# Eight weight slots at eight distances from the activations

### What is the reference?

```python
h = x
h = h + stick_breaking_mixer(rmsnorm(h, sb_norm[0]), sb_w_qkv[0], sb_w_o[0])
h = h + swiglu_ffn(rmsnorm(h, ffn_norm[0]), ffn_w_gate_up[0], ffn_w_down[0])
h = h + chunked_gmlp_mixer(rmsnorm(h, gm_norm[0]), gm_w_in[0], ...)
h = h + swiglu_ffn(rmsnorm(h, ffn_norm[1]), ffn_w_gate_up[1], ffn_w_down[1])
return rmsnorm(h, final_norm)
```

### What does the change do?

`w_hi` and `w_lo` were two tensors with four slots each. Now one tensor `ring` holds eight slots that alternate between high and low, each shifted by its own number of bytes: 8, 64, 256 and 384 for the four high slots, 40, 96, 320 and 448 for the low ones. `W0`, the ring's address, is a multiple of 512 bytes away from `xT` and from the region that holds `hid_hi` and `hid_lo`. `Q` is 32, `CH` 512, `KP` 2, `RING` 4.

```diff
-        w_hi = sb("w_hi", [P, RING, KP, CH], f32r)
-        w_lo = sb("w_lo", [P, RING, KP, CH], f32r)
+        HI_AT, LO_AT = (8, 64, 256, 384), (40, 96, 320, 448)
+        WB = KP * CH * 4
+        ring = sb("ring", [P, (2 * RING * WB + CH) // 4])
+        W0 = nc.lookup_mloc(ring).addr
+        assert (W0 - nc.lookup_mloc(xT).addr) % CH == 0
+
+        def slot(name, n, at):
+            e = at % Q // 4
+            flat = nc.alloc_sbuf_tensor_at(name, [P, KP * CH + (8 if e else 0)], f32r, offset=W0 + n * WB + at // Q * Q)
+            return flat[:, e:e + KP * CH].rearrange("p (k n) -> p k n", k=KP)
+
+        w_hi = [slot(f"w_hi{i}", 2 * i, HI_AT[i]) for i in range(RING)]
+        w_lo = [slot(f"w_lo{i}", 2 * i + 1, LO_AT[i]) for i in range(RING)]
...
-        lead_in = sb("lead_in", [P, (nc.lookup_mloc(w_hi).addr - used_up_to) % CH // 4])
+        lead_in = sb("lead_in", [P, (W0 - used_up_to) % CH // 4])
...
-                nc.scalar.activation(w_hi[:, p % RING], raw[:, p % RING], ACT.Copy).then_inc(hi_ready, 1)
+                nc.scalar.activation(w_hi[p % RING][:, :], raw[:, p % RING], ACT.Copy).then_inc(hi_ready, 1)
...
-                        nc.tensor.matmul(dst, hi[:, kt, rs], w_hi[:, p % RING, k], start=(kt == 0), stop=False)
-                        nc.tensor.matmul(dst, hi[:, kt, rs], w_lo[:, p % RING, k], start=False, stop=False)
-                        last = nc.tensor.matmul(dst, lo[:, kt, rs], w_hi[:, p % RING, k], start=False,
+                        nc.tensor.matmul(dst, hi[:, kt, rs], w_hi[p % RING][:, k], start=(kt == 0), stop=False)
+                        nc.tensor.matmul(dst, hi[:, kt, rs], w_lo[p % RING][:, k], start=False, stop=False)
+                        last = nc.tensor.matmul(dst, lo[:, kt, rs], w_hi[p % RING][:, k], start=False,
                                                 stop=(kt == K - 1))
```

More of the change, by code:

```diff
@@ L98, in hybrid_trunk @@
         used_up_to = nc.lookup_mloc(moments).addr + 32
-        lead_in = sb("lead_in", [P, (nc.lookup_mloc(w_hi).addr - used_up_to) % CH // 4])
+        lead_in = sb("lead_in", [P, (W0 - used_up_to) % CH // 4])
         region = sb("region", [P, 2 * KF * S])
         R0 = nc.lookup_mloc(region).addr
-        assert (R0 - nc.lookup_mloc(w_hi).addr) % CH == 0
+        assert (R0 - W0) % CH == 0
         HB = KF * S * 4
@@ L419, in _ @@
             act.wait_ge(w0_half_loaded, 16)
-            nc.scalar.activation(w_hi[:, 0, 0:KP // 2], raw[:, 0, 0:KP // 2], ACT.Copy).then_inc(w0_half_hi, 1)
+            nc.scalar.activation(w_hi[0][:, 0:KP // 2], raw[:, 0, 0:KP // 2], ACT.Copy).then_inc(w0_half_hi, 1)
             act.wait_ge(raw_loaded[0], 16)
-            nc.scalar.activation(w_hi[:, 0, KP // 2:KP], raw[:, 0, KP // 2:KP], ACT.Copy).then_inc(hi_ready, 1)
+            nc.scalar.activation(w_hi[0][:, KP // 2:KP], raw[:, 0, KP // 2:KP], ACT.Copy).then_inc(hi_ready, 1)
             x_pair_gained(1, 2)
@@ L610, in split @@
                 dve.wait_ge(hi_ready, base + it * per + p + 1)
-                nc.vector.tensor_tensor(w_lo[:, p % RING], raw[:, p % RING], w_hi[:, p % RING].bitcast(f32),
+                nc.vector.tensor_tensor(w_lo[p % RING][:, :], raw[:, p % RING], w_hi[p % RING][:, :].bitcast(f32),
                                         ALU.subtract).then_inc(lo_ready, 1)
@@ L721, in _ @@
             dve.wait_ge(w0_half_hi, 1)
-            nc.vector.tensor_tensor(w_lo[:, 0, 0:KP // 2], raw[:, 0, 0:KP // 2], w_hi[:, 0, 0:KP // 2].bitcast(f32),
+            nc.vector.tensor_tensor(w_lo[0][:, 0:KP // 2], raw[:, 0, 0:KP // 2], w_hi[0][:, 0:KP // 2].bitcast(f32),
                                     ALU.subtract).then_inc(w0_half_lo, 1)
             dve.wait_ge(hi_ready, 1)
-            nc.vector.tensor_tensor(w_lo[:, 0, KP // 2:KP], raw[:, 0, KP // 2:KP],
-                                    w_hi[:, 0, KP // 2:KP].bitcast(f32), ALU.subtract).then_inc(lo_ready, 1)
+            nc.vector.tensor_tensor(w_lo[0][:, KP // 2:KP], raw[:, 0, KP // 2:KP],
+                                    w_hi[0][:, KP // 2:KP].bitcast(f32), ALU.subtract).then_inc(lo_ready, 1)
             x_pair_low(1)
@@ L1267, in _ @@
                             kt = (t - PF) * KP + k
-                            nc.tensor.matmul(dst, hid_hi[:, kt, rs], w_hi[:, t % RING, k], start=False, stop=False)
-                            nc.tensor.matmul(dst, hid_hi[:, kt, rs], w_lo[:, t % RING, k], start=False, stop=False)
-                            last = nc.tensor.matmul(dst, hid_lo[:, kt, rs], w_hi[:, t % RING, k], start=False,
+                            nc.tensor.matmul(dst, hid_hi[:, kt, rs], w_hi[t % RING][:, k], start=False, stop=False)
+                            nc.tensor.matmul(dst, hid_hi[:, kt, rs], w_lo[t % RING][:, k], start=False, stop=False)
+                            last = nc.tensor.matmul(dst, hid_lo[:, kt, rs], w_hi[t % RING][:, k], start=False,
                                                     stop=(kt == KF - 1))
```

### What did one profiled run look like?

One profiled execution on the slowest core, in us unless ns is written; L12 is line 12 of the kernel. 1 busy time (PEld: TensorE's weight loads), 2 busy tenths in 40 slices (PEclk: granted clock), 3 DMA queues, 4 the chain that ended last, 5 costly groups with the idle time before them and its releaser, 6 DMA issues.

```text
span 2120.7 us, 27389 instructions
## 1 busy us (share of the span) xinstructions
PE 2107.0 (99%) x9513; PEld 1747.9 (82%) x9513; DVE 1329.0 (63%) x1582; ACT 971.2 (46%) x1106; POOL 15.9 (1%) x29
## 2 busy tenths in 40 slices
PE   9999999999999999999999999999999999999998
PEld 7888888888888888888888888888888888888886
DVE  6787786566666676644445565556666676664444
ACT  6555555544444444444345444554444444444443
POOL 1000000000000000000000000000000000000000
PEclk9999999999999999999999999999999999999999
DMA  7555555566666666555656665566666666665554
GB/s 262 186 168 169 179 176 169 178 200 191 195 193 193 192 194 192 194 189 179 208 189 199 185 203 176 187 186 193 193 193 192 193 192 193 189 198 194 194 193 144
DMA packets 207130, 402.47 MB, mean 190 GB/s; under 512 B 12304, under 2 KB 12896, under 8 KB 206688
## 3 DMA queue, kind: packets, MB, share of 16 engines
q1 hardware_dynamic: 206352, 398.51, 60.5%
q0 software_dynamic: 688, 3.18, 0.4%
q10 hardware_dynamic: 32, 0.01, 0.0%
HBM read 399.55 MB, written 2.10 MB: 189 GB/s over the span
## 4 chain that ended last, share of the span: by engine, by line
PE 99%; DMA 0%; DVE 0%; issue 0%; ACT 0%; SPq 0%; POOLq 0%; POOL 0%; DVEq 0%; ACTq 0%
PE acc L1003 32%; PE acc L1005 32%; PE acc L1004 32%; PE tp L1013 1%; PE tp L1227 0%; DMA h<-in_x 0%; PE tp L1063 0%; PE tp L1053 0%; PE tp L1076 0%; PE tp L1054 0%; PE tp L1055 0%; PE tp L1077 0%; PE tp L1075 0%; PE acc L1270 0%; PE acc L1268 0%
## 5 line engine op out<-in xcount | busy, mean ns | idle before, releaser
L611 DVE TENSOR_TENSOR w_lo<-raw,w_hi 128x1024 fp32r<-128x1024 f32 x751 | 915.7, 1224 | 641.1 <-ACT w_hi L332 638.5
L332 ACT ACTIVATE w_hi<-raw 128x1024 fp32r<-128x1024 f32 x751 | 793.2, 1061 | 935.8 <-PE acc L1005 930.9
L1003 PE MATMUL acc<-w_hi,xT 128*128 128x512 f32 x2048 | 800.5, 391 | 0.0
L1004 PE MATMUL acc<-w_lo,xT 128*128 128x512 f32 x2048 | 797.6, 389 | 0.0
L1005 PE MATMUL acc<-w_hi,xT 128*128 128x512 f32 x2048 | 797.6, 389 | 0.0
L1005 PEld LDWEIGHTS acc<-w_hi,xT 128*128 128x128 f32 x2048 | 384.8, 188 | 80.5
L1003 PEld LDWEIGHTS acc<-w_hi,xT 128*128 128x128 f32 x2048 | 384.8, 188 | 78.8
L1004 PEld LDWEIGHTS acc<-w_lo,xT 128*128 128x128 f32 x2048 | 385.0, 188 | 78.4
L1003 PE MATMUL acc<-w_hi,hid_hi 128*128 128x512 f32 x944 | 368.4, 390 | 0.0
L1005 PE MATMUL acc<-w_hi,hid_lo 128*128 128x512 f32 x944 | 367.5, 389 | 0.0
L1004 PE MATMUL acc<-w_lo,hid_hi 128*128 128x512 f32 x944 | 367.3, 389 | 0.0
(11 more groups left out here) (121 smaller groups left out, 503.2 us busy)
## 6 DMA issues: line engine op xcount, KB each, us to landing
raw<-in_ffn_w_gate_up SPq DMA_DIRECT2D x352, 512.0 KB, 4.5
raw<-in_ffn_w_down SPq DMA_DIRECT2D x176, 512.0 KB, 4.0
raw<-in_sb_w_qkv SPq DMA_DIRECT2D x95, 512.0 KB, 4.4
raw<-in_gm_w_in SPq DMA_DIRECT2D x64, 512.0 KB, 4.3
raw<-in_sb_w_o SPq DMA_DIRECT2D x32, 512.0 KB, 4.0
raw<-in_gm_w_o SPq DMA_DIRECT2D x32, 512.0 KB, 4.1
h<-in_x SPq DMA_DIRECT2D x3, 512.0 KB, 8.9
gain_bc<-in_gm_v_norm POOLq DMA_DIRECT2D x1, 1024.0 KB, 8.3
```

The source lines that it names most:

```text
L332: nc.scalar.activation(w_hi[:, p % RING], raw[:, p % RING], ACT.Copy).then_inc(hi_ready, 1)
L611: nc.vector.tensor_tensor(w_lo[:, p % RING], raw[:, p % RING], w_hi[:, p % RING].bitcast(f32), ALU.subtract).then_inc(lo_ready, 1)
L1003: nc.tensor.matmul(dst, hi[:, kt, rs], w_hi[:, p % RING, k], start=(kt == 0), stop=False)
L1004: nc.tensor.matmul(dst, hi[:, kt, rs], w_lo[:, p % RING, k], start=False, stop=False)
```

### How fast was the old version?

| what | before |
|---|---|
| time, median of 3 | 2122.47 us (2122.41 to 2122.79) |
| profiled execution, its own time | 2122.39 us |
| its span | 2120.7 us |
| TensorE busy | 2107.0 us, 99% |
| weight loads busy (PEld) | 1747.9 us, 82% |
| VectorE busy | 1329.0 us, 63% |
| ScalarE busy | 971.2 us, 46% |
| HBM | 189 GB/s over the span |

### Faster or slower?

Change in run time: +2.2%.

The changed kernel takes 2170.82 us (median of 4 runs, 2169.61 to 2171.21) against 2122.63 us before (median of 4 too, 2122.41 to 2123.16): 48.2 us more, a ratio of 1.0225 with a 95% interval of 1.0212 to 1.0238. Its profiled execution took 2169.61 us with a span of 2167.9 us, 47.2 us over the span before.

What follows compares the result with a forecast made beforehand. The prediction took TensorE's chain of wide matmuls to bound the kernel and added some 19 us, 40% of a 47 us bound, to 2122.5 us, forecasting 2141 us with a range of 2104 to 2172.

Steps and rivals of the forecast that it cites:

- TensorE's chain bounds the kernel: Whole kernel: TensorE holds 99% of the chain, nearly all in three lines multiplying activations by weight pieces, 226.5 ns a matmul.
- Slower writes at the odd starts 8 and 40: ScalarE and VectorE weight writes: any slowing would be absorbed, since VectorE sits idle for 641 us before them.
- A bound of 5.2 ns a matmul: Six matmuls just behind the attention products took 231.7 ns each; that pace on all 9,024 wide matmuls would cost 47 us.
- Only some of the distances collide: Wide matmuls: the streams collide at some distances only, so 40% of the 47 us was taken, some 19 us.
- The other side: Wide matmuls: equal starts already stall; winning 3 ns each saves 27 us, ending at 2095 us; chance of faster 0.22.
- No effect: Wide matmuls: the moving and stationary streams never meet, leaving 2122 us; chance of staying within 0.2% was 0.30.

### Why the direction was right and the size was wrong

The change made the kernel slower by 48.2 us, 2122.63 to 2170.82 us. The main cause: the moving weights no longer all start where the stationary activations do, modulo 512 bytes, but at eight different distances from them, and then the wide matmuls (128 x 512), which are the whole critical path, follow each other every 232.0 ns instead of every 226.6. The steps between wide matmuls add up to 47.2 us more over the trace, which is all of the span's growth. That it is the starts of the slots, and not the new ring, is shown by the same ring with all weights 256 bytes off the activations: 2122.89 us, against 2122.60 for the kernel before beside it. That it is the distance is shown for 64 bytes: with all weights 64 bytes off the kernel took 2141.99 us, and with the activations moved by the same 64 bytes 2124.13. For the other starts the distance is inferred; at 8 and 40, which are no multiples of 32, the address itself may have a part.

- **TensorE's chain bounds the kernel, and the price is in the pace of the wide matmuls.** Right. The chain is PE at 99% before and after, TensorE waits for nobody new, and no write got longer.
- **Slower writes at the odd starts 8 and 40 would be absorbed.** Right, and there was next to nothing to absorb: with every slot at 8 the writes took 1226 and 1061 ns, against 1224 and 1061 before.
- **A bound of 5.2 ns a matmul, from a slower stretch behind the attention.** The number is close to what the change cost on the mean, 5.3 ns. Nothing ties that stretch to the distances, so the closeness is luck as far as these runs show. It is no bound, either: with every slot at 8 the pace was 232.8 ns, 6.2 over the 226.6 before. Why that stretch of the old kernel was slow was not tried.
- **Only some of the distances collide, so 40% of the bound, 19 us.** This is the step that failed. It was a guess of a share, with no row behind it. The runs put the share at about all, for three reasons. With one distance for all eight slots, 256 was free and 64 cheap (2.3 ns a matmul), but 8 cost 6.2 ns; with the high and the low slot of each pair together at 40, 96, 384 or 448 the mean was 6.4. The distances do not act on their own matmul alone: high slots at 256 with low ones at 320 took 2168.76 us, 44.6 over the kernel before beside it, and ran at 232.1 ns, though two thirds of these matmuls have a distance that costs nothing when all share it. And the changed kernel mixes two distances in every group of three matmuls. The term should have been 5.3 ns x 9,024 = 48 us.
- **The other side: that equal starts are the colliding place.** No run bears it out. Equal starts (226.6 ns before, 226.7 with weights and activations both moved by 64) and starts 256 apart (226.6) gave the shortest paces seen, and every other setting tried was slower.
- **No effect, if the two streams never meet.** It fell when all weights moved 64 bytes off the activations: 2141.99 us against 2122.60. The Trainium skill says in "TensorE: Matmul & The Clock Gate", "Step-by-step: what each phase is for", that TensorE has two independent read ports into SBUF, one for the streaming operand and one for the weight load. By that rule alone one would look for no effect of the distance; the measurement decides, and here the distance moved the pace from 226.6 to 228.9, 232.8 and 233.0 ns. Where the two streams meet, if they do, no run shows.

What stays open: why 0 and 256 bytes are free and the other distances tried are not, whether a common 320 costs what 64 does, why the three matmuls of a group pay unequally at one common distance, and how one stream out of step slows its neighbours. That the concurrent weight load is the partner of the collision is inferred from the dependence on the activations' place; a kernel without these loads was not tried.

### What carries over to other kernels?

Where float32r matmuls of 512 columns run back to back with a new weight load each, put all moving operands and all stationary ones on one common distance, and keep it the same for every buffer of a ring. Of the common distances tried here, 0 and 256 bytes (modulo 512) cost nothing and 64 and 8 did; moving one third of the streams from 256 to 320 cost about 45 us of 2124. Read the start-to-start steps in the timeline, not the durations: TensorE is 99% busy in both pages, and the 2.3% stands only in the steps and in the gaps between weight loads. In a forecast, do not scale the price of a stream out of step by the share of buffers touched: here its neighbours paid as well.

### What did the runs show that was not expected?

- A common distance of 256 bytes is as good as none: distance 0 ran at 226.6 ns, 256 at 226.6, 64 at 228.9, 8 at 232.8.
- Mixed distances cost more than the sum of their parts: all slots at 256 ran at 226.6 ns and all at 64 at 228.9, but high slots at 256 with low slots at 320, 64 bytes further, at 232.1.
- One common distance does not slow all matmuls alike: with all slots at 64 the gaps in front of two of the three lines of weight loads grew by 8.1 and 5.8 us over 2,048 loads, and those of the third did not grow.
- A start that is a multiple of 32 bytes is no protection: the slots at 40, 96, 384 and 448, of which three are such multiples, ran at 233.0 ns, and those at 8 at 232.8.
- The weight loads themselves hardly change, 188 to 190 ns in every kernel; what grows is the time between them.
